# Three projections of a two-block transformer kernel: source split, stream scaling and low-part subtractions are placed elsewhere

### Which function is being tuned?

```python
gate_a = jax.nn.sigmoid(parts["gate_a"] + b_gate[l][:D_MODEL])
gate_b = jax.nn.sigmoid(parts["gate_b"] + b_gate[l][D_MODEL:])
merged = gate_a * (o_a @ w_proj_a[l]) + gate_b * (o_b @ w_proj_b[l])
x = x + merged @ w_out[l]
```

### What does the change do?

In the second join, the split of the second job's source moves from the end of the first job's `put` to the work beside the first job: on ScalarE ahead of the gates' sigmoids (piece 24), on VectorE at piece 32. The eight scalings of the stream (`xT`) on VectorE move from the second job's units (pieces 40 to 54) to the third job's (66 to 122). Jobs marked `late` (queries and keys of the first block, the second job of either join) make a unit's low part after the next unit is stored, and ScalarE splits the next weights ahead of the slot's last high part. The scaled queries and keys get four rows of buffer, where there were two.

```diff
     def put(self, eng, name, k, r):
...
+        last_late = k + 1 == self.n or self.plan[k + 1]["j"].needs == "chunks"
         for u in range(j.per_slot):
...
             elif j.then:
+                if j.late and u == j.per_slot - 1:
+                    self.split_next(eng, name, k, r)
                 eng.wait_ge(core.unit_stored["dve"], self.stored0["dve"] + self.units[m][1])
                 j.then(eng, i, u).then_inc(core.squared, 1)
             if j.follow and name == "dve":
-                eng.wait_ge(core.squared, self.follow0 + self.units[m][3])
-                j.follow(eng, i, u).then_inc(core.followed, 1)
+                self.follow_pending(eng)
+                self.pending = (j, i, u, m)
+                if not j.late or last_late and i == j.slots - 1 and u == j.per_slot - 1:
+                    self.follow_pending(eng)
+            elif name == "dve":
+                self.follow_pending(eng)
             self.begin_next(eng, name, k, u)
-        if k == 0 and self.third_early:
...
+        if not (j.late and name == "act"):
+            self.split_next(eng, name, k, r)
...
+    def follow_pending(self, dve):
+
+        if self.pending:
+            j, i, u, m = self.pending
+            self.pending = None
+            dve.wait_ge(self.core.squared, self.follow0 + self.units[m][3])
+            j.follow(dve, i, u).then_inc(self.core.followed, 1)
...
-            scaled = core.arena[:, mark - 2 * T:mark].rearrange("p (a t) -> p a t", a=2)
+            scaled = core.arena[:, mark - 4 * T:mark].rearrange("p (a t) -> p a t", a=4)
...
                 if step == 4:
+                    act.drain()
+                    join["project"].source_hi(act, 2, 0)
                     open_gates(act)
                     act.drain()
...
+                if step == 4:
+                    join["project"].source_lo(dve, 2, 0)
                 if step > 5:
                     c = step - 6
...
                     dve.scalar_tensor_tensor(out=xT[:, c, :], in0=xT[:, c, :], scalar=col["norm_final"][:, c:c + 1],
                                              in1=ps[:, 5, :], op0=ALU.mult, op1=ALU.mult)
-                    if c == DC - 1:
-                        dve.drain()
+                    dve.drain()
...
+            OUT_AT = (1, 5, 17, 22, 24, 36) + tuple(range(66, 66 + 8 * DC, 8))
...
-                    then=gated_hi, follow=gated_lo),
+                    then=gated_hi, follow=gated_lo, early="beside", late=True),
...
-                beside=Beside(6 + DC, at=(1, 5, 17, 22, 24, 36) + tuple(range(40, 40 + 2 * DC, 2)),
+                beside=Beside(6 + DC, at=dict(pe=OUT_AT, act=OUT_AT, dve=OUT_AT[:4] + (32,) + OUT_AT[5:]),
```

More of the change, by code:

```diff
@@ L201, in __init__ @@
     def __init__(self, kind, weights, act, kc, cols, slots, store, on="act", nt=T, needs=False, source=None,
-                 follow=None, with_last=False, fresh=None, then=None, early=False):
+                 follow=None, with_last=False, fresh=None, then=None, early=False,
+                 late=False):
         self.kind, self.weights, self.act, self.kc, self.cols = kind, weights, act, kc, cols
@@ L205, in __init__ @@
         self.source, self.follow, self.with_last, self.fresh = source, follow, with_last, fresh
-        self.then, self.early = then, early
+        self.then, self.early, self.late = then, early, late
         self.per_slot = -(-cols // P) if kind == "features" else nt // P
@@ L258, in __init__ @@
         self.next, self.ahead, self.source_ahead, self.begun = None, 0, False, 0
-        self.third_early = False
+        self.third_early, self.pending = False, None
         assert core.top <= core.weights_at, core.top
@@ L474, in multiply, with split_next @@
                 self.aside("pe", pe, self.pieces_before(k, u) + c + 1)
-    def put(self, eng, name, k, r):
+    def split_next(self, eng, name, k, r):
         core, step = self.core, self.plan[k]
[L479 to L492, removed]
-                eng.wait_ge(core.squared, self.follow0 + self.units[m][3])
-                j.follow(eng, i, u).then_inc(core.followed, 1)
-            self.begin_next(eng, name, k, u)
+        j, first = step["j"], step["first"]
         if k == 0 and self.third_early:
@@ L510, in put @@
                 self.next.split_lo(eng, 0, 0)
+    def put(self, eng, name, k, r):
+        core, step = self.core, self.plan[k]
+        j, i, first = step["j"], step["i"], step["first"]
+        last_late = k + 1 == self.n or self.plan[k + 1]["j"].needs == "chunks"
+        for u in range(j.per_slot):
+            m = first + u
+            self.aside(name, eng, self.pieces_before(k, u + 1))
+            if j.on == name:
+                eng.wait_ge(core.unit_ready, self.unit0 + m + 1 + r * len(self.units))
+                if j.with_last:
+                    e, c = self.units[m - j.per_slot][:2]
+                    eng.wait_ge(core.unit_stored[e], self.stored0[e] + c + r * self.count[e])
+                j.store(eng, i, u, core.ps[:, m % self.BANKS, :], r).then_inc(core.unit_stored[name], 1)
+            elif j.then:
+                if j.late and u == j.per_slot - 1:
+                    self.split_next(eng, name, k, r)
+                eng.wait_ge(core.unit_stored["dve"], self.stored0["dve"] + self.units[m][1])
+                j.then(eng, i, u).then_inc(core.squared, 1)
+            if j.follow and name == "dve":
+                self.follow_pending(eng)
[4 more added lines that the diff above has]
+                self.follow_pending(eng)
+            self.begin_next(eng, name, k, u)
+        if not (j.late and name == "act"):
+            self.split_next(eng, name, k, r)
         if k + 1 < self.n and self.plan[k + 1]["source"] and not self.plan[k + 1]["j"].early:
@@ L1009, in scaled_store @@
             def scaled_store(eng, u, acc, scale):
-                return eng.scalar_tensor_tensor(out=scaled[:, u % 2, :], in0=acc, scalar=scale, in1=root1.scale,
+                return eng.scalar_tensor_tensor(out=scaled[:, u % 4, :], in0=acc, scalar=scale, in1=root1.scale,
                                                 op0=ALU.mult, op1=ALU.mult)
@@ L1018, in k_hi @@
                     for copy in (lower, upper):
-                        ins = act.activation(key_parts[copy, 0, 2 * u + n, :], scaled[rows, u % 2, :], ACT.Copy)
+                        ins = act.activation(key_parts[copy, 0, 2 * u + n, :], scaled[rows, u % 4, :], ACT.Copy)
                 return ins
@@ L1024, in k_lo @@
                     for copy in (lower, upper):
-                        ins = dve.tensor_tensor(key_parts[copy, 1, 2 * u + n, :], scaled[rows, u % 2, :],
+                        ins = dve.tensor_tensor(key_parts[copy, 1, 2 * u + n, :], scaled[rows, u % 4, :],
                                                 key_parts[rows, 0, 2 * u + n, :].bitcast(F32), ALU.subtract)
@@ L1029, in q_store, with q_hi, q_lo @@
             def q_store(eng, i, u, acc, r):
-                return scaled_store(eng, u, acc, HD ** -0.5)
-            def q_hi(act, i, u):
+                return scaled_store(eng, 2 * i + u, acc, HD ** -0.5)
+            def q_hi(act, i, u, at):
                 for n, rows in enumerate((lower, upper)):
-                    ins = act.activation(q_parts[rows, 4 * i + 2 * u + n, :], scaled[rows, u % 2, :], ACT.Copy)
+                    ins = act.activation(q_parts[rows, 4 * i + 2 * u + n, :], scaled[rows, (2 * at + u) % 4, :], ACT.Copy)
                 return ins
-            def q_lo(dve, i, u):
+            def q_lo(dve, i, u, at):
                 for n, (rows, others) in enumerate(((lower, upper), (upper, lower))):
                     head = 4 * i + 2 * u + n
-                    ins = dve.tensor_tensor(q_parts[others, head, :], scaled[rows, u % 2, :],
+                    ins = dve.tensor_tensor(q_parts[others, head, :], scaled[rows, (2 * at + u) % 4, :],
                                             q_parts[rows, head, :].bitcast(F32), ALU.subtract)
@@ L1058, in stage_attention, with queries @@
             normed1 = NormedPair(core, xT, col["norm_mix"], root1, hT, hP1, (s_x_parked, 16))
[L1059 to L1065, removed]
+            def queries(first, slots, before_q):
+                return Job("features", columns_of(w, DC, 256, first * 256), xP1, DC, 256, slots,
+                           lambda eng, i, u, acc, r: q_store(eng, before_q + i, u, acc, r), on="dve",
+                           then=lambda act, i, u: q_hi(act, first + i, u, before_q + i),
+                           follow=lambda dve, i, u: q_lo(dve, first + i, u, before_q + i), late=True)
+            jobs = [queries(0, 2, 0),
+                    Job("features", columns_of(w, DC, 256, OFF_K), xP1, DC, 256, 1, k_store, on="dve", then=k_hi, follow=k_lo, late=True),
+                    queries(2, 2, 3),
                     Job("tokens", columns_of(w, DC, 256, OFF_V), xP1, DC, 256, 1, v_store),
@@ L2187, in stages_ssd @@
```

(2 more changed lines are left out.)

### What does the profiler show before the change?

One profiled execution on the slowest core, in us unless ns is written; L12 is line 12 of the kernel. 1 busy time (PEld: TensorE's weight loads), 2 busy tenths in 40 slices (PEclk: granted clock), 3 DMA queues, 4 the chain that ended last, 5 costly groups with the idle time before them and its releaser, 6 DMA issues.

```text
span 2360.1 us, 32542 instructions
## 1 busy us (share of the span) xinstructions
PE 2223.3 (94%) x12005; PEld 1863.0 (79%) x12005; DVE 1404.1 (59%) x2174; ACT 1082.0 (46%) x1863; POOL 346.5 (15%) x431
## 2 busy tenths in 40 slices
PE   7899999999999999899999999999989997989997
PEld 6788878888887888688888889977778886857774
DVE  5657446777777655653343445758646757366665
ACT  4455445766666434532233314644333353345552
POOL 1000001121111000000000002942334430011011
PEclk9999999999999999999999999999989999899999
DMA  5221522232223523223232313131010033359995
GB/s 199 79 88 24 107 92 70 62 92 67 70 62 129 178 68 111 90 92 105 90 107 89 107 55 126 59 103 45 19 45 1 1 108 107 145 216 406 418 404 194
DMA packets 169179, 273.23 MB, mean 116 GB/s; under 512 B 9865, under 2 KB 142297, under 8 KB 159193
## 3 DMA queue, kind: packets, MB, share of 16 engines
q1 hardware_dynamic: 164585, 255.22, 32.1%
q0 software_dynamic: 4464, 16.25, 1.8%
HBM read 240.00 MB, written 31.46 MB: 115 GB/s over the span
## 4 chain that ended last, share of the span: by engine, by line
PE 78%; DVE 8%; ACT 6%; DVEq 3%; issue 2%; POOL 1%; DMA 1%; POOLq 1%; ACTq 0%; SPq 0%
PE ps L184 19%; PE ps L186 18%; PE ps L185 18%; PE ps L3775 3%; ACT pair L371 1%; PE ps L3194 1%; PE ps L3177 1%; PE ps L1141 1%; DVE pair L377 1%; PE ps L1678 1%; PE ps L1700 1%; PE ps L3739 1%; PE ps L3145 1%; PE ps L2775 1%; PE ps L1119 1%
## 5 line engine op out<-in xcount | busy, mean ns | idle before, releaser
L186 PE MATMUL ps<-pair,pair 128*128 128x512 f32 (+1 forms) x2216 | 798.5, 360 | 0.0
L184 PE MATMUL ps<-pair,pair 128*128 128x512 f32 (+1 forms) x1960 | 725.7, 370 | 35.7 <-DVE pair L430 8.7
L185 PE MATMUL ps<-pair,pair 128*128 128x512 f32 (+1 forms) x1960 | 725.6, 370 | 0.0
L186 PEld LDWEIGHTS ps<-pair,pair 128*128 128x128 f32 x2216 | 422.6, 191 | 63.5
L184 PEld LDWEIGHTS ps<-pair,pair 128*128 128x128 f32 x1960 | 374.8, 191 | 95.9 <-issue 29.9
L185 PEld LDWEIGHTS ps<-pair,pair 128*128 128x128 f32 x1960 | 374.1, 191 | 63.5 <-issue 7.2
L377 DVE TENSOR_TENSOR pair<-ring,pair 128x2048 fp32r<-128x2048 f32 x95 | 219.1, 2306 | 163.9 <-ACT pair L371 163.7
L371 ACT ACTIVATE pair<-ring 128x2048 fp32r<-128x2048 f32 x102 | 194.7, 1909 | 199.3 <-PE ps L186 188.1
L1912 DVE SCALAR_TENSOR_TENSOR arena<-arena 128x512 f32<-128x512 f32 x128 | 98.0, 766 | 21.5 <-issue 12.1
L184 PE MATMUL ps<-part,pair 128*128 128x512 f32 x256 | 102.6, 401 | 6.3 <-DVE part L3549 4.9
L184 PE MATMUL ps<-pair,ring_rounded 128*128 128x512 f32 x256 | 102.0, 398 | 3.3 <-DVE ring_rounded L1900 2.3
(11 more groups left out here) (556 smaller groups left out, 3812.3 us busy)
## 6 DMA issues: line engine op xcount, KB each, us to landing
ring<-in_w_in SPq DMA_DIRECT2D x54, 1024.0 KB, 6.6
arena<-in_w_exp_down SPq DMA_DIRECT2D x23, 1024.0 KB, 10.6
ring<-in_w_up SPq DMA_DIRECT2D x16, 1024.0 KB, 5.5
ring<-in_w_down SPq DMA_DIRECT2D x16, 1024.0 KB, 5.1
ring<-in_w_exp_gate SPq DMA_DIRECT2D x16, 1024.0 KB, 8.4
ring<-in_w_exp_up SPq DMA_DIRECT2D x16, 1024.0 KB, 10.7
expert_results<-arena SPq DMA_DIRECT2D x22, 512.0 KB, 11.0
ring<-in_w_in SPq DMA_DIRECT2D x16, 512.0 KB, 6.1
```

Of the source, the lines that this page charges most:

```text
L184: nc.tensor.matmul(out, lhs[1], rhs[0], start=start, stop=False)
L185: nc.tensor.matmul(out, lhs[0], rhs[1], start=False, stop=False)
L186: return nc.tensor.matmul(out, lhs[0], rhs[0], start=False, stop=stop)
```

### How fast was the old version?

| what | us |
|---|---|
| time, median of 3 (lowest to highest) | 2363.68 (2360.01 to 2363.82) |
| the profiled execution's own time | 2361.83 |
| its span in the profile | 2360.1 |
| TensorE matmuls busy | 2223.3 (94% of the span) |
| VectorE busy | 1404.1 (59%) |
| ScalarE busy | 1082.0 (46%) |
| the second join's matmuls in that span | from 1939.3 to 2047.9 |

### Did it help?

Faster: a run takes 1.4% less time than it did.

The changed kernel takes 2331.21 us (median of four, 2323.71 to 2332.92), the kernel before, timed beside it, 2362.16 us (2360.01 to 2363.82). The ratio is 0.9862 with a 95% interval of 0.9842 to 0.9883: faster by 31 us, about twice what was forecast.

A forecast was written before the change was run, and what follows sets the result against it. TensorE in the second join was taken to wait on VectorE's chain and a late source split: 5.3 + 5.8 + 4.3 and smaller gaps, at most 17.9 us, less 1.9, so 2363.7 - 16, say 2348 us, range 2343 to 2356.

The forecast's parts named there:

- the other two places: First block's query and key projection, and the first join: no gain counted, as their weights are split a slot ahead.
- Idle time of 5.3 us ahead of the second job: Second join: TensorE idles 5.30 us because the second job's source is split only after ScalarE opens the gates.
- VectorE's load ahead of the third: Second join's second job: TensorE idles 5.8 of 14.4 us behind VectorE's stores, eight scalings and low parts.
- the restarts at half rate: Second join, after both gaps: 23 matmuls take 9.55 us where the full rate needs 5.2; 4.3 us counted.
- 17.9 at most: Second join's second and third jobs end at about 2030 instead of 2047.9: 5.3 + 5.8 + 4.3 and smaller gaps.
- one wait on VectorE: Second join: 1.9 us kept back, since VectorE's queue holds the weights' split ahead of the second job's first store.
- That the gain lasts to the end: After the second join the experts take transfers at TensorE's pace, so the 16 us should last to the end.
- The way to slower: In eleven late slots the last high part stands behind a 1.91 us weights' copy; chance of slower 0.04.
- the forecast's rival: TensorE waits for the weights' copy in each of eleven late slots: 21 us against 16, ending at 2369; slower 0.04.

### Why was the prediction wrong in size and right in the second join?

The 31 us (28.9 between the two profiled executions) come from two places. In the first block's query and key projection, 11.9 us, the cause is that low parts no longer hold up VectorE's queue. In the second join, 16.7 us, it is three parts of like size: the earlier split of the source, the moved scalings and the later low parts (7.0, 5.9 and 7.2 us, each put back alone). The forecast had 16 us, all of them in the second join; what made the outcome about twice that is the first place.

- **The step that failed: nothing was counted for the other two places, "since their weights are split a whole slot ahead".** A slot ahead in the program is no distance in time. In the query and key projection VectorE begins its first store only at 45.84 us, behind the norm, and then waited 1.34 us for ScalarE's copy in each of eight query units and 2.6 us in each of two key units, 15.9 us in all. The split of the next weights stands in the same queue behind those units (10.6 of the 15.9 us came first), so TensorE idled 2.46 and 3.59 us for weights and ran at half rate after each. In the changed order the waits fell to 0.7 us and the stretch from 78.43 to 66.58 us. With this projection alone put back to its old order, the kernel took 2343.51 us where the changed one took 2331.21, and the stretch 78.43 us. The list of TensorE's waits in the profile before had the line, 6.1 us for the weights' low parts in this projection.
- **Which half of the new order does it.** In that projection, with only the low parts later, 11.0 of the 11.9 us stayed (67.47 us); with only the weights' split earlier on ScalarE, the stretch took 80.21 us, 1.8 more than before.
- **The second join: 16 us forecast, 16.7 measured.** Idle time of 5.3 us ahead of the second job, VectorE's load ahead of the third and the restarts at half rate were the right terms. That the size fits so well is in part luck: the forecast took 1.9 us off its 17.9 at most for one wait on VectorE, and no such wait came; what kept the join under the 17.9 us was, for the most part, two float32 matmuls of the stream's norm between those jobs' 288, which it hadn't counted and which took 1.09 us. Put back alone, the source's split cost 7.0 us, the scalings 5.9 and the immediate low parts 7.2; the sum, 20.1, is more than 16.7. The last two load VectorE in the same 18 us, which would explain the excess; no kernel had both put back.
- **The first join: nothing forecast, nothing found** (160.0 and 160.1 us).
- **That the gain lasts to the end** held: 28.6 us of the two stretches are in the 28.9 by which the profiled spans differ. Gains and losses of unchanged stretches, of up to 3.2 us, nearly cancel.
- **The way to slower**, a weights' copy ahead of the slot's last high part, is small where it was tried: alone it cost 1.8 us in the first projection (one profiled execution; the times don't show it), where VectorE then waited 3.74 us for a key copy instead of 2.6. Together with the later low parts the same order gains 0.9 us. The 21 us of the forecast's rival never came.

The Trainium skill, "Perfetto Trace Analysis", section "Optimization Strategy", advises to take the gaps of the engine one optimizes within a regime, find what updates the semaphore it waits on, and make that start sooner. This case's traces agree: the longest TensorE gaps of the two stretches (5.31, 3.59 and 2.46 us) each named a VectorE subtraction. In the first projection the cause lay one step further, in what VectorE itself waited for (15.9 us for ScalarE).

### What carries over to other kernels?

An engine that stores a result, sends it to a second engine and waits for the answer before its next store pays the other's time in every unit; doing the answered work one unit later cost two more rows of buffer here and took 15.9 us of waiting down to 0.7. Before a split or load is called early enough, look at where its operation stands in its engine's queue in time, not in the program. And waits of TensorE of a few microseconds are to be priced with the matmuls at half rate that can follow: here they added 4.0 us to 7.8 and 5.6 us to 11.0.

### What did the runs show of the hardware?

How many matmuls run at half rate differs between executions where nothing else does. One unchanged stretch shows it, from the matmuls of the norm's sums ahead of the feed-forward weights' split to a later copy of weights: the same 422 matmuls, the same longest waits (2.2 and 0.6 us). Before:

```profile
1358.20:1442.70 84.50, 81.74 (x422) 70.29 (x421) 40.10 (x71) 19.76 (x26) 0.00 (x0) 0.96 0.32 100
```

and after:

```profile
1343.60:1431.30 87.70, 84.95 (x422) 72.33 (x421) 40.11 (x71) 19.74 (x25) 0.00 (x0) 0.92 0.31 96
```

3.2 us more at a granted clock of 0.92 in place of 0.96. Behind the wait of 2.2 us the matmuls ran at the full rate in the kernel before, and the first of them at half rate in the kernel after. Such differences are as large as some of the parts that were tried, which is why stretches that the edit touches were compared, beside the times. The Trainium skill, "TensorE: Matmul & The Clock Gate", section "What's actually happening", states two clocks, 1.2 and 2.4 GHz, and that the number of slow matmuls at a kernel's start varies from run to run. The traces agree on the two rates: 128x512 matmuls follow each other by 0.43 us in the slow stretches and by 0.225 us (36.05 us for 160) in the fast one. The variation they show in the middle of a kernel.
